# Stick-breaking values multiplied tile by tile inside the loop of the products with x

### What does this kernel compute?

```python
xn = rmsnorm(x, norm_gain)                                   # x (1, 512, 2048) and (8, 8, 2048), f32
rq, rk, rv, rg, sq, sk, sv, sg, gr, gs = split(xn @ w_in)    # w_in (2048, 14336)
# retention, 8 heads: q, k of 128 (rotary), v of 256; chunks of 128 with a state (128, 256) per head
o_ret = (q k^T * decay) v + cross_decay * q S ;  S_new = gamma^C S + (k * k_decay)^T v
# stick-breaking attention, 8 heads of 128
z = q k^T * D**-0.5 + bias ;  a = exp(log_sigmoid(z) + sum_{s<j<t} log_sigmoid(-z_j)) for s < t
o_sb = a v                                                    # v = xn @ w_in[:, sv]
merged = sigmoid(gr) * ((GN(o_ret) * silu(rg)) @ w_ret_proj) + sigmoid(gs) * ((o_sb * silu(sg)) @ w_sb_proj)
y = rmsnorm(x + merged @ w_out, final_norm_gain)              # also returned: sk, sv, and the retention states
```

### What was edited?

The loop over tiles takes the stick-breaking values too. Their weights are packed by tile (a unit now holds two tiles of all 8 heads), and at the end of each tile's turn `sb_values` multiplies the tile's eight stick-breaking products into PSUM banks 3 and 4, which stay open over all 16 tiles. AP keeps only the retention half: tile m writes at 15 - m and 16 - m, and the next tile's retention half is written over this tile's stick-breaking half. The products have one set of banks (0 to 2), so tile m + 1 starts only when tile m is evicted. 28 gate units are ahead of the loop and 28 in it: two in each of 12 tiles, one in each of 4. The matmuls with the cached values move up behind the fourth gate group, and the sigmoids of the gates run two tiles later. The places of the units are laid out anew: AP's freed space gives two places (P0, P3), and the places inside AP are gone. The transfer of the retention state is issued later.

The diff, cut:

```diff
-U_SV = U_GATE + N_GATE
-UNITS_AFTER = 10 * (3,) + 3 * (2,) + 3 * (0,)
+UNITS_AFTER = 12 * (2,) + 4 * (1,)
 N_EARLY = N_GATE - sum(UNITS_AFTER)
 LATE = [[N_EARLY + sum(UNITS_AFTER[:m]) + i for i in range(UNITS_AFTER[m])] for m in range(KT)]
-U_RVC = U_SV + N_SV
+LOOP = []
+for _m in range(KT):
+    LOOP += [("g", n) for n in LATE[_m]] + ([("s", _m // 2)] if _m % 2 else [])
+U_G = [U_GATE + n if n < N_EARLY else U_LATE + LOOP.index(("g", n)) for n in range(N_GATE)]
+U_SV = [U_LATE + LOOP.index(("s", j)) for j in range(N_SV)]
+U_RVC = U_LATE + len(LOOP)
...
-LATE_RAW = ((0, (1, ZE0, QT0, GT0)), (1, (1, ZE0, ZZ0, QT0, GT0)), (6, (1, ZE0, ZZ0, X0, GT0)), (8, (1, ZE0, ZZ0, X0)),
-            (9, (1, ZE0, X0, X1)), (11, (1, X0, X1)))
+LATE_RAW = ((0, (1, ZE0, ZZ0, P0, GT0)), (5, (1, ZE0, ZZ0, P0, X0, GT0)), (8, (1, ZE0, ZZ0, P0, X0)), (9, (1, ZE0, ZZ0, P0, X0, X1)),
+            (13, (1, ZE0, ZZ0, P0, X0, X1, X2)))
 LATE_HIGH = (0, 2, 3)
-SV_RAW = (X2, 1, X0, X1, 0, 2, 3, X3)
...
-QUEUE = [v for u in range(UNITS) if not U_GATE <= u < U_GATE + 3 for v in (*AHEAD.get(u, ()), u)]
+LOOP_QUEUE = []
+for _m in range(KT):
+    LOOP_QUEUE += [U_G[n] for n in LATE[_m]] + ([U_SV[_m // 2]] if _m % 2 == 0 else [])
+IN_ORDER = [*range(U_LATE), *LOOP_QUEUE, *range(U_RVC, UNITS)]
+QUEUE = [v for u in IN_ORDER if not U_GATE <= u < U_GATE + 3 for v in (*AHEAD.get(u, ()), u)]
...
-    if u < U_SV:
-        tile = next(m for m in range(KT) if u - U_GATE in LATE[m])
-        return list([at for first, at in LATE_RAW if first <= tile][-1])
-    if u < U_SV + N_SV:
-        return [SV_RAW[u - U_SV]]
-    at = [0, 1, 2, 3, X3, X2, X0]
+    if u < U_RVC:
+        tile = 2 * U_SV.index(u) if u in U_SV else next(m for m in range(KT) if U_G.index(u) in LATE[m])
+        at = [at for first, at in LATE_RAW if first <= tile][-1]
+        return [p for p in at if p != GT0 or u in U_G]
+    at = [1, ZE0, ZZ0, P0, X0, X2, 0, 2, 3, P3]
+    if u >= U_RVC + 6:
+        at += [X3]
...
-        AP = sb("AP", [P, KT, 2 * H, OWN], ap_at)
+        AP = sb("AP", [P, KT + 1, H, NP], ap_at)
...
+        def tile_of(m):
+            return AP[:, KT - 1 - m:KT + 1 - m, :, :].rearrange("p t h n -> p (t h) n")
...
-                if U_LATE <= u < U_RVC and SLOT[u] in (X0, X1, X2, X3):
+                if SLOT[u] == P0:
+                    sp.wait_ge(S["z_mm"], HEADS)
+                    sp.wait_ge(S["a_made"], KEYT)
+                    sp.wait_ge(S["k_ev"], HEADS + 1)
+                    sp.wait_ge(S["cached_mm"], 1)
+                    sp.wait_ge(S["w_used"], QT0_LAST + 1)
+                if SLOT[u] == P3:
+                    sp.wait_ge(S["w_used"], U_G[-1] + 1)
+                if U_LATE <= u < U_WSB and SLOT[u] in (X0, X1, X2, X3):
                     sp.wait_ge(S["ax_mm"], 4 * (1 + (X0, X1, X2, X3).index(SLOT[u])))
...
-                for c in (c for c in range(1, 4) if u == U_LATE + XN_BEFORE[c]):
+                for c in (c for c in range(1, 4) if u == U_G[N_EARLY + XN_BEFORE[c]]):
                     sp.wait_ge(S["w_used"], U_LATE)
                     sp.dma_start(XN[:, 4 * c:4 * c + 4, :], xn[:, 4 * c:4 * c + 4, :]).then_inc(S[f"xn_in{c}"], 16)
...
-                if u == U_RVC + 1:
+                if u == U_RV + 8:
+                    sp.wait_ge(S["ax_mm"], KT)
                     sp.dma_start(ST[:, :, :], state).then_inc(S["state_in"], 16)
-                    sp.wait_ge(S["w_used"], U_SV + 1 + SV_RAW.index(X1))
+                    sp.wait_ge(S["w_used"], X1_LAST + 1)
                     sp.dma_start(GAINB[0:OWN, :], gn_gain.broadcast_to([OWN, H * DV])).then_inc(S["gn_in"], 16)
...
                     for c in range(KEYT):
                         mm = pe.transpose(PS[:, 6, c * P:(c + 1) * P], KC[:, c, :], IDENT[:, :])
                     mm.then_inc(S["kc_back"], 1)
-            pe.wait_ge(S["values_in"], 16 * PAGES)
-            pe.wait_ge(S["exp_made"], 5)
-            pe.wait_ge(S["kc_made"], 1)
-            for b in range(2):
-                for c in range(KEYT):
-                    for n in range(4):
-                        h = 4 * b + n
-                        mm = pe.matmul(PS[STRIP[n], 6 + b, 0:D], ZZ[:, c, HQ + h * TS:HQ + (h + 1) * TS], VC[:, c, h, :],
-                                       start=c == 0, stop=c == KEYT - 1)
-            mm.then_inc(S["cached_mm"], 1)
+                if g == 3:
+                    pe.wait_ge(S["values_in"], 16 * PAGES)
+                    pe.wait_ge(S["exp_made"], 5)
+                    pe.wait_ge(S["z_ret"], H)
+                    pe.wait_ge(S["kc_made"], 1)
+                    for b in range(2):
+                        for c in range(KEYT):
+                            for n in range(4):
+                                h = 4 * b + n
+                                mm = pe.matmul(PS[STRIP[n], 5, b * D:(b + 1) * D], ZZ[:, c, HQ + h * TS:HQ + (h + 1) * TS],
+                                               VC[:, c, h, :], start=c == 0, stop=c == KEYT - 1)
+                    mm.then_inc(S["cached_mm"], 1)
...
                 return out
+            def sb_start():
+                for half in HALF:
+                    pe.matmul(PS[half, 3, :], ONES[:, 0:NP], LATER[:, P - 1:P].broadcast_to([P, GW]), start=True, stop=False)
+                pe.wait_ge(S["xs_scaled"], 1)
+            def sb_values(m):
+                u = U_SV[m // 2]
+                if m % 2 == 0:
+                    pe.wait_ge(S[f"raw_in{SLOT[u]}"], 16 * NTH[u])
+                w = RAW[SLOT[u]][:, m % 2 * H * D:(m % 2 + 1) * H * D]
+                pe.wait_ge(S["ax_act"], m + 1)
+                pe.wait_ge(S["ax_dve"], m + 1)
+                for p in range(H // 2):
+                    for odd in range(2):
+                        h = 2 * p + odd
+                        pe.matmul(PS[HALF[odd], 3, p * D:(p + 1) * D], AP[:, KT - 1 - m, h, :], w[:, h * D:(h + 1) * D],
+                                  start=False, stop=m == KT - 1 and p == H // 2 - 1)
+                for n in range(4):
+                    mm = pe.matmul(PS[STRIP[n], 4, 0:DV], XS[:, m, :], w[:, n * DV:(n + 1) * DV], start=m == 0, stop=m == KT - 1)
+                if m % 2 == 1:
+                    assert nu[0] == u
+                    mm.then_inc(S["w_used"], 1)
+                    nu[0] += 1
             for m in range(KT):
                 if m % 4 == 0:
                     pe.wait_ge(S[f"xn_in{m // 4}"], 16)
-                if m >= 2:
-                    pe.wait_ge(S["ax_act"], m - 1)
-                    pe.wait_ge(S["ax_dve"], m - 1)
+                if m >= 1:
+                    pe.wait_ge(S["ax_act"], m)
+                    pe.wait_ge(S["ax_dve"], m)
...
                     for n, (lhs, of, wide) in enumerate(((high, MOVH, MOVHW), (high, MOVL, MOVLW), (low, MOVH, MOVHW))):
-                        pieces = parts(of, wide, c, m % 2 * 3)
+                        pieces = parts(of, wide, c, 0)
...
                 mm.then_inc(S["ax_mm"], 1)
                 if m == 0:
-                    pe.wait_ge(S["cached_ev"], 1)
+                    sb_start()
                 for n in LATE[m]:
                     gate_unit(n)
-            pe.wait_ge(S["ax_act"], KT)
-            pe.wait_ge(S["ax_dve"], KT)
-            pe.wait_ge(S["xs_scaled"], 1)
-            for p in range(H // 2):
-                ws = [next_unit() for _ in range(2)]
-                for k in range(KT):
-                    for odd in range(2):
-                        pe.matmul(PS[HALF[odd], 0, p * D:(p + 1) * D], AP[:, k, 2 * p + odd, 0:NP], ws[odd][:, k * D:(k + 1) * D],
-                                  start=k == 0, stop=k == KT - 1)
-                for k in range(KT):
-                    for n in range(4):
-                        at = k * D + n % 2 * (D // 2)
-                        mm = pe.matmul(PS[STRIP[n], 1, p * (D // 2):(p + 1) * (D // 2)], XS[:, k, :], ws[n // 2][:, at:at + D // 2],
-                                       start=k == 0, stop=k == KT - 1)
-                        if k == KT - 1 and n % 2 == 1:
-                            mm.then_inc(S["w_used"], 1)
+                sb_values(m)
...
                 first, last = half == 0, half == 1
                     for odd in range(2):
-                        pe.matmul(PS[HALF[odd], 4 + p, 0:DV], AP[:, half * 8 + k, H + 2 * p + odd, 0:NP],
-                                  value_block(ws[odd], us[odd], k), start=first and k == 0, stop=last and k == 7)
+                        pe.matmul(PS[HALF[odd], 4 + p, 0:DV], AP[:, KT - half * 8 - k, 2 * p + odd, :],
+                                  ws[odd][:, k * DV:(k + 1) * DV], start=first and k == 0, stop=last and k == 7)
...
                     raw_high(m + 2)
                 act.wait_ge(S["ax_mm"], m + 1)
-                bank = m % 2 * 3
-                act.activation(AP[:, m, :, 2 * GR:NP].rearrange("p h (r i) -> p r h i", r=2),
-                               PS[:, bank, :].rearrange("p (r h i) -> p r h i", r=2, i=GR), ACT.Copy, scale=G[:, m:m + 1])
```

(145 more changed lines are left out.)

### What did one profiled run look like?

How to read it: one execution, slowest core, us unless ns; L and a number is a source line. 1 busy time by engine, 2 the same in 40 slices (tenths; PEclk the granted TensorE clock), 3 DMA queues, 4 the chain that set the end, 5 groups by cost and what they waited for, 6 DMA issues and landing times.

```text
span 762.0 us, 13517 instructions; the slowest of 8 cores (751.7 to 762.0 us)
## 1 busy us (share of the span) xinstructions
PE 723.6 (95%) x5996; PEld 538.3 (71%) x5996; DVE 386.1 (51%) x474; ACT 282.3 (37%) x304; POOL 22.3 (3%) x33
## 2 busy tenths in 40 slices
PE   8999999999999999989999999999779996999985
PEld 7958988899999998646777777778676652333331
DVE  3865343424596557777977876663014245221022
ACT  4733333222612123676777877865000000000001
POOL 0321000002000000000000000000000000000000
PEclk8999899999999999999999999999999999799998
DMA  8996345444542144999978856478969999999981
GB/s 258 327 311 192 128 175 179 172 157 155 204 172 106 56 147 148 327 335 334 325 249 304 320 231 234 156 273 271 277 226 322 337 333 332 310 341 341 344 318 32
DMA packets 30022, 185.92 MB, mean 244 GB/s; under 512 B 3468, under 2 KB 4236, under 8 KB 9140
## 3 DMA queue, kind: packets, MB, share of 16 engines
q1 hardware_dynamic: 26908, 176.47, 68.0%
q10 hardware_dynamic: 1872, 4.39, 1.7%
q0 software_dynamic: 1184, 4.20, 1.6%
HBM read 180.85 MB, written 4.19 MB: 243 GB/s over the span
## 4 chain that ended last, share of the span: by engine, by line
PE 81%; DMA 12%; DVE 3%; issue 2%; ACT 1%; DVEq 0%; SPq 0%; ACTq 0%
PE PS L549 16%; DMA RAW<-w_all 10%; PE PS L774 9%; PE PS L553 8%; PE PS L892 7%; PE PS L530 7%; PE PS L527 6%; PE PS L526 6%; PE PS L852 4%; PE PS L899 3%; PE PS L789 2%; PE PS L856 2%; PE PS L618 2%; DMA XT<-xt 1%; DVE LOW L1191 1%
## 5 line engine op out<-in xcount | busy, mean ns | idle before, releaser
L1191 DVE TENSOR_TENSOR LOW<-RAW,HIGH 128x2048 fp32r<-128x2048 f32 x87 | 197.5, 2290 | 105.9 <-ACT HIGH L965 104.9
L965 ACT ACTIVATE HIGH<-RAW 128x2048 fp32r<-128x2048 f32 x87 | 164.9, 1913 | 123.6 <-DMA RAW<-w_all 71.4
L526 PE MATMUL PS<-HIGH,OWNH 128*72 128x512 f32 x280 | 111.3, 397 | 3.4 <-ACT HIGH L965 3.3
L527 PE MATMUL PS<-HIGH,OWNL 128*72 128x512 f32 x280 | 110.8, 396 | 0.0
L549 PE MATMUL PS<-XGH,HIGH 128*128 128x260 f32 x480 | 99.5, 289 | 0.0
L549 PE MATMUL PS<-XGL,HIGH 128*128 128x260 f32 x480 | 97.8, 286 | 0.0
L530 PE MATMUL PS<-LOW,OWNH 128*72 128x512 f32 x280 | 77.3, 398 | 0.9 <-DVE LOW L1191 0.9
L549 PEld LDWEIGHTS PS<-XGH,HIGH 128*128 128x128 f32 x480 | 75.2, 192 | 0.5
L549 PEld LDWEIGHTS PS<-XGL,HIGH 128*128 128x128 f32 x480 | 75.3, 192 | 0.0
L553 PE MATMUL PS<-XGH,LOW 128*128 128x260 f32 x480 | 60.1, 282 | 0.0
L526 PEld LDWEIGHTS PS<-HIGH,OWNH 128*72 128x72 f32 x280 | 39.7, 142 | 28.4 <-issue 4.6
(11 more groups left out here) (210 smaller groups left out, 789.7 us busy)
## 6 DMA issues: line engine op xcount, KB each, us to landing
RAW<-w_all SPq DMA_DIRECT2D x152, 1024.0 KB, 13.6
XN<-xn SPq DMA_DIRECT2D x4, 1024.0 KB, 8.8
XT<-xt SPq DMA_DIRECT2D x3, 1040.0 KB, 17.9
RAW<-w_own SPq DMA_DIRECT2D x3, 1024.0 KB, 7.5
k_new<-KTB ACTq DMA_DIRECT2D x8, 260.0 KB, 6.2
XT<-xt SPq DMA_DIRECT2D x2, 520.0 KB, 10.7
DEC<-decay_tab ACTq DMA_DIRECT2D x1, 1024.0 KB, 5.3
ST<-state SPq DMA_DIRECT2D x1, 1024.0 KB, 15.3
```

Of the source, the lines that this page charges most:

```text
L526: pe.matmul(bank[0:OWN, :], high[:, k0 + j, :], wh[:, cols], start=first and j == 0, stop=False)
L527: pe.matmul(bank[0:OWN, :], low[:, k0 + j, :], wh[:, cols], start=False, stop=False)
L965: act.activation(high_part(n)[:, :], RAW[SLOT[u]][:, :], ACT.Copy).then_inc(S["hi_made"], 1)
L1191: dve.tensor_tensor(LOW[slot][:, :], RAW[slot][:, :], high_part(n)[:, :].bitcast(F32), ALU.subtract)\
```

### What were the times without the change?

| | before |
|---|---|
| median of 3 runs | 762.84 us |
| the profiled execution's own time | 763.84 us |
| span of its slowest core (core 0) | 762.0 us |
| PE busy | 723.6 us (95%) |
| DVE busy | 386.1 us (51%) |
| ACT busy | 282.3 us (37%) |
| HBM read | 180.85 MB |

### Faster or slower?

The kernel now needs 1.8% more time.

The changed kernel is slower: ratio to the kernel before 1.0185, 95% interval 1.0147 to 1.0224. Its two undisturbed runs took 776.32 and 775.51 us, against 760.38 to 763.08 us before. Whether the slowdown is above 2% these runs leave open. Executions in which cores of a die had a lower granted clock (here 792.26 and 793.31 us) are left out of every comparison, and the one profile of such an execution, that of the last experiment, is read on the die that kept its clock.

A forecast was written before the change was run, and what follows sets the result against it. TensorE was taken to bound the loop, and late value units to hold it up behind the loop. The sum 762.8 - 13 + 3.5 gave 753 us, taken as 752, range 745 to 760, chance of faster 0.87.

The forecast's parts named there:

- The values behind the loop cost waits and slow matmuls, which go when they move into the loop.: Behind the loop: 10.0 us of idle time goes, and some 3 us for matmuls at the lower clock after waits.
- The eight value units come through the loop's spare DMA time.: In the loop: the DMA share is only 0.73, so the eight value units fit; no time added.
- The loop keeps its length near 168 us.: In the loop: some 22 us of stick-breaking products enter, eight gate units worth 22 us leave; length near 168 us.
- Eight more gate units ahead of the loop cost 2.5 us above their 22.: Ahead of the loop: a unit takes 3.1 us to arrive against 2.8 to use; eight more add some 2.5 us.
- One set of product banks costs 1 us.: In the loop: evictions have two gate units to hide behind, one in the last tiles; may cost another 1 us.
- The later transfers start about as much earlier, so the rest keeps its length.: Further on: TensorE's waits of 8.1 us for ORET and 3.2 us for DMA stay; that part's length is unchanged.
- The strongest way to be slower was a stall of 1 us in each of the 16 tiles.: In the loop: one bank set and extra waits stall TensorE, early gates starve longer; 767 us, chance of slower 0.08.

The follow-up runs named there:

- the last experiment: P3 given to the sixth retention value unit and XG0 to the tenth, against the kernel with only P3 later: 756.50, 756.61 and 757.60 us, ratio 0.9899 to the kernel before.

### Why was the prediction wrong?

The forecast was 752 us, faster than the 762.8 us before; the kernel takes 776 us, 1.85% slower than before (interval 1.47% to 2.24%).

The main cause: **the transfer queue stands still for 34 us near the end of the loop over tiles, and the stage behind the loop then starves.** The weights come over one queue, which SyncE issues in order, into a set of places. The new place P3 can be filled only after the last gate unit is used; the first unit behind the loop is given it; and nothing behind it is issued meanwhile. From 540 to 557 us the core moves 1 GB/s. With only P3 offered eight units later the kernel takes 762.6 us (ratio 1.0017), and with those places and the same wait put back by hand 775.4 and 775.8 us. That pair shows the cause with nothing else changed. A second, smaller hold of the same kind (the place XG0, free only after both units of the core's own head are used) stops the queue for 11.0 us more, 7 of them with silent transfers. With P3 and XG0 both given to later units the kernel takes 756.6 us on another chip, ratio 0.9899 (0.9847 to 0.9950). That the second hold is worth the difference between the ratios 1.0017 and 0.9899 rests on this one run, which moves two places, and on the waits: from the first own-head product to the first output projection the cores take up to 63.2 us with the second hold and at most 59.1 without.

Point by point:

- *The values behind the loop cost waits and slow matmuls, which go when they move into the loop.* Right. Their 8 us of waits for units are gone: with both holds out TensorE goes from the loop into the own-head products with no wait (cores 0 to 3). The Trainium skill, page "Perfetto Trace Analysis", section "Optimization Strategy", says that where the most contended engine changes over time, interleaving the regimes may help; this case agrees once the queue runs. Before, the DMA share was 0.73 in the loop and TensorE was busy for 27.0 of 37 us behind it; interleaved and with both holds out, the ratio is 0.9899.
- *The eight value units come through the loop's spare DMA time.* Right for these eight, which landed in time. But the loop's DMA share fell to 0.66 instead of rising, because of the hole at its end: from 383 to 523 us it is 0.77, and with only P3 later it is 0.77 over the whole loop.
- *The loop keeps its length near 168 us.* Wrong by 7.5 us on this core: 383.3 to 558.8 us is 175.5; the other seven cores take about 174.6. A tile with two gate units takes 11.55 us (443.03 to 454.58 us in the chain). Its products take 4.42 us where they took 4.21, and its stick-breaking part 1.57 (1.02 + 0.55) where four pairs of 5.61 us over 16 tiles give 1.40. That is 0.38 us a tile, 6 us in all; the rest is in the first tile, which takes 12.7 us (383.3 to 395.96; four matmuls that open the banks are 1.0 of it), and in the fourth, 12.2 us. The 0.2 us of the products arise where they start behind the sample's matmuls: the first of them takes 0.50 us in place of 0.39, and the later ones run as before. In the kernel before, the one tile whose products started behind matmuls of that form (those with the cached values, at 361.04 us) took 4.42 us too. Why that is so, no run shows.
- *Eight more gate units ahead of the loop cost 2.5 us above their 22.* About right over all cores. On core 0 the start moved by only 22.3 us, from 361.0 to 383.3, but the mean over the eight cores moved by 24.3, from 356.9 to 381.2, which is 2 us above.
- *One set of product banks costs 1 us.* As small as forecast: TensorE's waits for evictions in the loop add up to 0.8 us on core 0, and they stand ahead of the stick-breaking matmuls, not of the products.
- *The later transfers start about as much earlier, so the rest keeps its length.* This is the step that failed and turned the sign. I took it from the amount of data and the saturated stream, and never asked, for each unit, which place it gets and what frees that place. The diff had both: P3's wait for the last gate unit and its position among never-used places. From the own-head products to the end the kernel took 210.6 us where it had taken 197.3 (core 0); with both holds out, 195.3. So that part does keep its length, but only when no place holds the queue.
- *The strongest way to be slower was a stall of 1 us in each of the 16 tiles.* It didn't happen: TensorE's waits in the loop add up to 1.6 us. The way in which the kernel did become slower was not among those named.

The waiting engine is worth a word. The Trainium skill, page "DMA: Bandwidth & Descriptors", section "Anatomy of one DMA — SWDGE (gpsimd) path", notes, in its account of transfers issued by GpSimd, that a semaphore wait happens on the issuing sequencer before dispatch and that the DMA engines themselves don't wait on semaphores. The trace agrees for this queue, which SyncE issues: the wait of 34.2 us stands on SyncE's queue, and the 16 engines have a share of 0.00 in its second half (540 to 557 us).

The sum, taken again as means over the eight cores: with only P3 later the own-head products start at 555.1 us in place of 560.7, so 5.6 us earlier where the forecast had 9.5; the longer loop takes the difference. From there to the end it is 195.8 us before and, with both holds out, 194.9. An estimate from these is 762.8 - 5.6 - 0.9, or 756 us, and the kernel with both holds out takes 0.9899 of the time before. So what the forecast of 752 us would have missed even without the holds is the longer loop, which it had put at nothing. The first hold adds 13 us to that (775.6 against 762.6, on one chip); the second, by the same means, 6 (200.9 against 194.9).

### What carries over to other kernels?

When one in-order queue feeds a ring of places, a unit's place is also the gate for every unit behind it. After each change of the layout list, in the order of issue, the place of each unit and the event that frees it, and look for a unit whose event comes later than those of its followers: give a late place to a later unit. Here the hold showed first as a low DMA share while TensorE was still fully busy, and it was paid in the 50 us that followed.

### What was not expected of the hardware?

- A hole of 17 us in the transfers passed while TensorE was 17.00 of 17 us busy at full clock; the wait of the queue that made the hole cost 13 us afterwards (775.6 us with it, 762.6 without): in waits of 5.1 and 5.8 us, and in clock. The granted clock was 0.82 from 557 to 576 us, a mean of the two levels 1.2 and 2.4 GHz, after TensorE had waited for the own-head unit; a group of 32 retention matmuls behind a wait took 6.46 us instead of 3.60.
- The same stick-breaking work, spread over 16 tiles, took 1.57 us a tile (25.1 us) against 22.4 us in one piece, though its sample part had 64 matmuls of 256 columns in place of 256 of 64.
- The products of a tile, started behind matmuls with only 8 stationary columns, took 4.42 us instead of 4.21, in both kernels: their first matmul took 0.50 us in place of 0.39.
